# Two neighbouring rows of the down weights per partition, and a loading queue that waits for the counts of the work itself

**Trace summary.** How to read it: one execution, slowest core, us unless ns; L and a number is a source line. 1 busy time by engine, 2 the same in 40 slices (tenths; PEclk the granted TensorE clock), 3 DMA queues, 4 the chain that set the end, 5 groups by cost and what they waited for, 6 DMA issues and landing times.

```text
span 1353.3 us, 21007 instructions
## 1 busy us (share of the span) xinstructions
PE 1297.8 (96%) x7962; PEld 654.4 (48%) x7963; DVE 425.3 (31%) x1098; ACT 296.7 (22%) x471; POOL 9.3 (1%) x20
## 2 busy tenths in 40 slices
PE   4999999999999999999999999999999999999886
PEld 2788888878833433433433433333343343343332
DVE  1386897332711311221221131131131131131113
ACT  2252002321321221221221122122122122121212
POOL 0010000000000000000000000000000000000000
PEclk9899999999899999999999999999999999999999
DMA  9766488167389999999999999569999999999996
GB/s 312 261 207 201 136 270 275 68 258 266 156 319 417 417 418 418 417 417 418 418 418 418 418 418 417 207 242 419 418 418 395 420 417 417 417 418 418 418 418 251
DMA packets 130701, 468.62 MB, mean 346 GB/s; under 512 B 8800, under 2 KB 61168, under 8 KB 97776
## 3 DMA queue, kind: packets, MB, share of 16 engines
q1 hardware_dynamic: 127408, 460.39, 86.1%
q0 software_dynamic: 1648, 6.60, 1.3%
q10 hardware_dynamic: 1616, 1.23, 0.4%
HBM read 467.13 MB, written 1.05 MB: 346 GB/s over the span
## 4 chain that ended last, share of the span: by engine, by line
PE 71%; SPq 18%; DMA 8%; issue 2%; DVE 2%; ACT 1%; DVEq 0%; ACTq 0%
PE bank L1610 25%; SPq L305 17%; PE bank L1643 13%; PE bank L1193 12%; DMA ring<-in_w_gu 4%; PE bank L1593 4%; PE bank L1578 3%; PE bank L1512 2%; DMA ring<-in_w_ada 2%; DMA mod<-in_w_gu 2%; PE bank L1478 2%; PE bank L1624 2%; PE bank L1375 1%; PE bank L1633 1%; PE bank L1387 1%
## 5 line engine op out<-in xcount | busy, mean ns | idle before, releaser
L1610 PE MATMUL bank<-ring,oT 128*64 128x512 f32 x1792 | 396.1, 594 | 12.1 <-DMA ring<-in_w_gu 12.1
L1610 PEld LDWEIGHTS bank<-ring,oT 128*64 128x64 f32 x1792 | 126.5, 137 | 275.7 <-issue 239.7
L1140 DVE COPY gates<-bank 128x512 f32<-128x512 f32 x37 | 25.6, 692 | 654.8 <-PE bank L1610 654.8
L1643 PE MATMUL bank<-ring,oT 128*64 128x512 f32 x928 | 205.5, 595 | 0.0
L1193 PE MATMUL bank<-hT,ring 128*128 128x256 f32 x640 | 142.7, 380 | 0.6 <-PE bank L1193 0.6
L1193 PEld LDWEIGHTS bank<-hT,ring 128*128 128x128 f32 x640 | 120.3, 190 | 19.7 <-issue 4.1
L593 ACT ACTIVATE gates<-bank 128x512 f32<-128x512 f32 x37 | 22.1, 597 | 465.5 <-PE bank L1610 465.5
L1643 PEld LDWEIGHTS bank<-ring,oT 128*64 128x64 f32 x928 | 64.2, 137 | 120.6 <-issue 117.3
L1593 PE MATMUL bank<-gates 64*128 64x512 f32 x304 | 75.5, 615 | 0.7 <-ACT gates L602 0.7
L1578 PEld LDWEIGHTS bank<-cst,qkv 128*128 128x128 bf16 x1824 | 55.3, 98 | 31.1 <-issue 31.1
L1610 PE MATMUL bank<-mod,oT 128*64 128x512 f32 x288 | 65.7, 594 | 3.3 <-DMA mod<-in_w_gu 3.3
(11 more groups left out here) (314 smaller groups left out, 1072.7 us busy)
## 6 DMA issues: line engine op xcount, KB each, us to landing
ring<-in_w_gu SPq DMA_DIRECT2D x192, 1024.0 KB, 18.5
ring<-in_w_down SPq DMA_DIRECT2D x96, 1024.0 KB, 21.9
mod<-in_w_gu SPq DMA_DIRECT2D x32, 1024.0 KB, 19.4
ring<-in_w_ada SPq DMA_DIRECT2D x24, 1024.0 KB, 7.9
ring<-in_w_in SPq DMA_DIRECT2D x22, 1024.0 KB, 9.3
hT<-in_w_gu SPq DMA_DIRECT2D x16, 1024.0 KB, 20.0
rows<-in_w_gu SPq DMA_DIRECT2D x16, 1024.0 KB, 18.1
mod<-in_w_down SPq DMA_DIRECT2D x16, 1024.0 KB, 21.6
```

The source lines that it names most:

```text
L1610: ins = pe.matmul(B[n][64 * half:64 * half + 64, :], xg[:, u * SLOTS:(u + 1) * SLOTS], w[:, half * F + n * 512:half * F + (n + 1) * 512], ...
L1643: ins = pe.matmul(B[2][64 * half:64 * half + 64, :], actT[:, f * SLOTS:(f + 1) * SLOTS], w[:, (f % 2) * D + half * 512:(f % 2) * D + (half ...
```

**Timings so far.**

| what | before |
|---|---|
| time, median of 3 runs | 1355.45 us (1354.63 to 1356.05) |
| the profiled execution | 1355.57 us, its span 1353.3 us |
| TensorE matmul busy | 1297.8 us (96%) |
| VectorE, ScalarE busy | 425.3 us, 296.7 us |
| moved by DMA | 468.62 MB in 130701 packets, 97776 of them under 8 KB |
| chain that ended last | PE 71%, SyncE's queue 18%, DMA 8% |
| TensorE busy in 100 to 200 us, 200 to 300 us | 98.03 us, 96.43 us |
| one job of TensorE where it doesn't wait (1068.20 to 1093.65 us) | 25.45 us |
| down unit: issue to landing | 21.9 us (median) |
| bias load `b_gu` (256 KB): issued at, issue to landing | 317.08 us, 6.7 us |

**Task.**

```python
def expert_block(args):                       # 32 experts, top 4 per token
    tok, e = args
    gu = x[tok] @ w_gu[e] + b_gu[e]           # 1024 -> 2048
    gate = jnp.minimum(gu[:, :D_FF], SWIGLU_LIMIT)
    up = jnp.clip(gu[:, D_FF:], -SWIGLU_LIMIT, SWIGLU_LIMIT)
    act = (up + 1) * gate * jax.nn.sigmoid(SWIGLU_ALPHA * gate)
    return act @ w_down[e] + b_down[e]        # 1024 -> 1024
```

**Patch.** Down unit v now puts rows 256v+2p and 256v+2p+1 into partition p, one run of 8 KB. The two copies to `gus` write each pair of 128 columns in the order even, odd, so that the transposes bring out the activations in that order of rows, and the bias is loaded in it as well, in four DMAs with runs of 128 bytes. In the mixer the counter `unit_used` is gone: the loading queue waits for the counts that the matmuls raise anyway (`proj`, `ya_ps`, `mix_ps`, and `ada_half`, raised by the first half of an adaLN pair), and TensorE's waits for its own matmuls are gone with it.

```diff
         def wait_used(engine, i):
-            rows_so_far = sum(kind == "row" for kind, _ in units[:i + 1])
-            if units[i][0] == "row":
-                engine.wait_ge(s["row_v"], rows_so_far)
+            kind = units[i][0]
+            if kind == "row":
+                engine.wait_ge(s["row_v"], sum(k == "row" for k, _ in units[:i + 1]))
+            elif kind in ("bra", "brb"):
+                engine.wait_ge(s["ya_ps"], 4 if i < BR0 + 2 else 8)
+            elif kind == "o":
+                engine.wait_ge(s["mix_ps"], i - O0 + 1)
             else:
-                engine.wait_ge(s["unit_used"], i + 1 - rows_so_far)
+                name = max((n for n in UNIT_OF if UNIT_OF[n] <= i), key=UNIT_OF.get)
+                if kind == "ada" and i == UNIT_OF[name]:
+                    engine.wait_ge(s["ada_half"], int(name[-1]) + 1)
+                else:
+                    engine.wait_ge(s["proj"], turns(name))
...
-                    src = A["w_down"][bass.ds(e, 1), v * 2 * P:(v + 1) * 2 * P, :].rearrange("e (f p) n -> p (e f) n", p=P)
-                    dst = dst.rearrange("p (f n) -> p f n", f=2)
+                    src = A["w_down"][bass.ds(e, 1), v * 2 * P:(v + 1) * 2 * P, :].rearrange("e (p f) n -> p (e f n)", p=P)
...
-            pool.dma_start(bgu, A["b_gu"]).then_inc(s["bgu_in"], 16)
+            bias_in = A["b_gu"].rearrange("(l f) (v b e) -> b l v f e", f=2, b=2, e=NE)
+            for b in range(2):
+                for f in range(2):
+                    pool.dma_start(bgu[64 * b:64 * b + 64, :].rearrange("l (v f e) -> l v f e", f=2, e=NE)[:, :, f, :],
+                                   bias_in[b, :, :, f, :]).then_inc(s["bgu_in"], 16)
...
+        def chunks(n):
+            return gus[:, n * 512:(n + 1) * 512].rearrange("p (v f x) -> p v x f", v=2, f=2)
...
-                act.activation(gus[:, 0:512], B[0][:, :], ACT.Copy).then_inc(s["gu_a"], 1)
+                act.activation(chunks(0), B[0][:, :].rearrange("p (v x f) -> p v x f", v=2, f=2), ACT.Copy).then_inc(s["gu_a"], 1)
...
-                v.tensor_copy(gus[:, 512:1024], B[1][:, :]).then_inc(s["gu_v"], 1)
+                v.tensor_copy(chunks(1), B[1][:, :].rearrange("p (v x f) -> p v x f", v=2, f=2)).then_inc(s["gu_v"], 1)
...
-            def finish_turn(ins, name):
-                ins.then_inc(s["proj"], 1)
-                pe.wait_ge(s["proj"], turns(name))
-                pe.sem_inc(s["unit_used"], 1)
...
                     if n == 0:
-                        ins.then_inc(s["unit_used"], 1)
-                finish_turn(ins, name)
+                        ins.then_inc(s["ada_half"], 1)
+                ins.then_inc(s["proj"], 1)
...
                 if halves[-1] == 1:
-                    finish_turn(ins, name)
+                    ins.then_inc(s["proj"], 1)
...
                 branch(0, j).then_inc(s["ya_ps"], 1)
-                if j % 4 == 3:
-                    pe.wait_ge(s["ya_ps"], j + 1)
-                    pe.sem_inc(s["unit_used"], 2)
...
                 ins.then_inc(s["mix_ps"], 1)
-                pe.wait_ge(s["mix_ps"], n + 1)
-                pe.sem_inc(s["unit_used"], 1)
```

More of the change, by code:

```diff
@@ L208, in build @@
         names = """const_in x_in small_in col_in wba_in x2_in rows_in modb_in bdn_in silu_c zeros sq_x ss_x ssx_e rt_x col_ps h_ok
-            unit_used row_v proj conv ract a_read sq_k ss_ps ss_e rtn qk_n ba_ps ba_sb bat_ps ax axe g_ok cum_ps
+            ada_half row_v proj conv ract a_read sq_k ss_ps ss_e rtn qk_n ba_ps ba_sb bat_ps ax axe g_ok cum_ps
             cum_a cum_v tr_ps ktok gcb_ps dt_v dt_a egb_a bb_ps kk_ps lt_v qk_v l_ps t1_v a_ps m_v x_ps tt_v
@@ L1108, in _ @@
             J = dve.value_load(table[0:1, NE:NE + 1], min_val=NE, max_val=MAXJ)
-            dve.wait_ge(s["bgu_in"], 16)
+            dve.wait_ge(s["bgu_in"], 64)
             settle()
```

**Effect.** Run time went down by 1.3%.

The kernel became faster: 1339.23 us (1337.13 to 1340.10) against 1355.75 us (1354.63 to 1357.97) measured beside it. The ratio is 0.9874 with a 95% interval of 0.9857 to 0.9891, a gain of about 16.5 us.

A forecast was written before the change was run, and what follows sets the result against it. TensorE was taken to bound the mixer, and the transfer rate the expert stage wherever experts have one job. 1355.45 us less 4.5 us (mixer waits) and 3.5 us (8 KB packets) gave 1347.5 us, range 1342 to 1353.5 us.

The forecast's parts named there:

- TensorE sets the pace of the mixer: Mixer: TensorE is busy nearly all of 100 to 300 us, so its time sets the pace.
- the size of the pause: Mixer, 26 turns and six more: next group starts 0.15 to 0.3 us late, 5 to 9.6 us; 4.5 us taken.
- a short gap would stay: Mixer: a short gap stays between groups in any case, one reason for taking 4.5 us out of 5 to 9.6 us.
- part of the gaps was covered by waits for VectorE: Mixer: some gaps precede a group that waits for VectorE anyway, another reason for taking only 4.5 us.
- the rate of transfers bounds much of the expert stage: Experts with one job: 12 MB takes about 30.2 us of transfers, TensorE 25.45 us; covers 375 to 724 and 905 to 1353 us.
- packets of 8 KB raise it: Expert stage, down weights: four units take 10.0 us and not 10.2 us; at most 6 us, 3.5 us taken.
- 26 experts on the rate: Expert stage: about 26 experts in 375 to 724 and 905 to 1353 us have their time set by transfers.
- the dip of the rate: Within one expert: 419 to 410 GB/s for about ten microseconds as 4 KB down packets should land; part of it bookkeeping.
- the strided copies have room: Expert stage, copies to gus: ScalarE's ends at 647.36 us, the transposes start at 648.06 us, so no cost.
- The way to slower that the prediction named: Copies of 2 us, not 0.6 us, delay transposes 0.7 us, 14 us in about 20 jobs; end about 1365 us.
- the bias load costs nothing: Bias load of 2,048 runs of 128 bytes: issued at 317 us, needed after 375 us, so no cost.

**Why the prediction had the sign right and half the size.**

**The outcome and its cause.** The kernel went from 1355.75 to 1339.23 us. Two independent parts made the gain. About 10 us came from TensorE no longer waiting in the mixer for its own last matmul to raise a count: with these waits dropped and nothing changed in the expert stage the kernel took 1346.04 us, 0.9919 of the time before, and with the wait and the raise put back into the changed kernel, for a counter that nobody reads, it took 1350.36 us and each turn 8.28 us as before, not 7.78 us. About 6 us came from down weights that arrive in packets of 8 KB and not 4 KB: with the new layout of the down weights, its copies and its bias alone, and TensorE's waits as before, it took 1351.26 us, 0.9962 of the time before, with transfers at 422 and not 418 GB/s. (A turn is TensorE's work on one or two units of mixer weights, at whose end it used to wait.)

**That TensorE sets the pace of the mixer** was right. In 100 to 300 us it had been busy for 194.5 of 200 us, and time taken off it showed up at the start of the expert stage, 9.9 us earlier.

**The step that failed first is the size of the pause, 0.15 to 0.3 us per turn, and the 4.5 us taken from it.** The prediction read the idle time in front of the next group, 0.30 us. With the waits gone there was no such time, and the next group also started 0.16 us before the recorded (modelled) end of the one ahead. The pause is therefore to be read as the distance from one group's start to the same group's start a turn later, 8.28 against 7.78 us: 0.50 us. The Trainium skill, in "TensorE: Matmul & The Clock Gate", section "Step-by-step: what each phase is for", says that the drain of one matmul overlaps the fill of the next, and that only an isolated one pays for it; the trace agrees in kind, with the 0.16 us. With TensorE's waits alone put back, without the raise, a turn took 8.06 us, so 0.28 us of the pause is the wait and 0.22 us the raise behind it. From the start of the first projection to the VectorE step behind the last output product it took 296.19 us and now 285.83 us, 10.4 us saved over 28 turns, 0.37 us on average; the four turns on `w_ada` in front waited for transfers and gave nothing.

**That a short gap would stay, and that part of the gaps was covered by waits for VectorE**, was the reason for 4.5 us where the prediction's own bounds were 5 to 9.6 us. No gap stayed in front of the groups compared, and the average of 0.37 us is three quarters of the 0.50 us, so about a quarter of it was not gained; whether the pause is shorter in some turns or other waits covered it was not taken apart. The discount put the forecast under its own lower bound without a number of its own.

**That the rate of transfers bounds much of the expert stage, and that packets of 8 KB raise it**, was right. The size was the second step that failed: 3.5 us, half of what was measured, 6.9 us in the stretches on the rate, less 0.6 us for slower jobs between them. Two figures in it were off. It counted 26 experts on the rate, but the chain and the loading queue's pauses show two stretches, 376 to 724 us and 1045 to 1329 us, together 632 us or 21 experts; between 905 and 1045 us TensorE was the slower of the two, and the ring filled up until the queue paused. And it took the dip of the rate, 419 to 410 GB/s, at little more than half, because windows behind it showed 426 GB/s. The 21 experts gained 0.33 us each, more than the 0.22 us of the undiscounted dip (4.19 MB at 419 and not 410 GB/s). In the first stretch the gain could hardly have been larger: TensorE waited for transfers for 3.27 us in it before, and for 0.15 us after. Since one expert has 512 packets fewer, 32 on each of 16 engines if they are spread evenly, that is an estimate of 0.33 us / 32 = about 10 ns per packet. The Trainium skill, in "DMA: Bandwidth & Descriptors", section "Why small descriptors are slow", names a fixed cost per packet of about 3 cycles; the trace agrees in that fewer packets took less time, here still from 4 to 8 KB. That it is the packets, and not the changed order of the rows in a load, is argued from this and was not tried by itself.

**That the strided copies have room** was right in its outcome and only just in its margin. They took 1.25 and 1.23 us in place of 0.60 and 0.69 us. Before, ScalarE's copy ended 0.70 us before the transposes started; after, it ends at 1197.58 us and they start at 1197.63 us (timeline of the changed kernel):

```profile
1196.19 1.57 PE L1583 MATMUL bank<-cst,qkv 128*128 128x64 bf16 x48
1196.31 1.27 ACT L609 ACTIVATE gates<-bank 128x512 f32<-128x512 f32 x1 [11.83 <-PE bank L1615]
1196.31 1.24 DVE L1156 COPY gates<-bank 128x512 f32<-128x512 f32 x1 [17.05 <-PE bank L1615]
1197.63 1.09 PE L1629 MATMUL bank<-cst,gates 128*128 128x128 f32 x8
```

A job of TensorE went from 25.45 to 25.50 us, and with plain copies in the changed kernel, which leaves out the order of the activations, the time was 1338.86 us, the same within the spread. The way to slower that the prediction named, copies of 2 us, was thus closer than it looked: the copies used up all the room they had. The 0.05 us per job is not fixed either: in three other kernels with the same strided copies these took 1155 to 1184 ns and a job 25.45 us.

**That the bias load costs nothing** was right: its four DMAs were issued from 309.23 us on and landed in 7.7 us (median), and the first gate/up matmul started at 366.17 us.

```profile
309.23 2.77 POOL L391 DMA_DIRECT2D mbx<-in_b_gu  x4
...
366.17 13.88 PE bank L1615 x64
```

**What to carry to other kernels.**

Let a consumer wait for the count that the last matmul raises itself; an engine on the critical path should not wait for its own work to pass a count on. Price such a wait by the distance from start to start of equal groups, not by the idle time shown: here 0.50 us where 0.30 us was shown. Times the turns that is an upper bound: 28 turns give 14 us, and 10.4 us were measured. Where transfers set the pace, count the packets: a reordering of the contraction that makes rows of a weight neighbours in one partition costs nothing in arithmetic, and here it gave 1.1% of the time of the stretches on the rate, as long as the reordering copies stay behind other work.

**What the runs showed of the hardware.**

A raise of a semaphore by TensorE's queue cost nothing by itself (1337.46 us, turns 7.78 us apart), but 0.22 us behind a wait for the engine's own matmul (8.28 against 8.06 us).

Copies from PSUM of 512 elements per partition, read in order but written alternately to two places 512 bytes apart, took 1250 ns on ScalarE and 1225 ns on VectorE, against 597 and 691 ns when written in order. The Trainium skill, in "SBUF — State Buffer", section "Door 1: The DMA port swizzle", says that accesses which cross to a new 16-byte line each time pay a penalty; the trace agrees, with a factor of 2.1 on ScalarE and 1.8 on VectorE.

The same strided copies stood at two levels. In the profiled executions of the change, and of the change with TensorE's waits put back, they took 1250 to 1258 ns on ScalarE and 1225 to 1233 ns on VectorE, and a job of TensorE 25.50 us. In three others (the expert stage's half alone; the change with the raise put back; with the wait and the raise put back) they took 1176 to 1184 ns and 1155 to 1168 ns, and a job 25.45 us. What sets the level stays open.
